# Summing the squares of both RMS norms of a tile on VectorE in fp32, with one TensorE product

### What is the reference?

```python
def rmsnorm(x, gain):
    xf = x.astype(jnp.float32)
    y = xf * lax.rsqrt(jnp.mean(xf * xf, axis=-1, keepdims=True) + EPS)
    return (y * gain.astype(jnp.float32)).astype(x.dtype)
...
    for i in range(DEPTH):
        h = rmsnorm(x, norm_mix_gain[i])
        z = h @ w_in[i]
...
        x = x + y @ w_out[i]
        x = x + conv_ffn(rmsnorm(x, norm_ffn_gain[i]), ffn_w_up[i], ffn_conv_w[i], ffn_w_down[i])
```

### What was edited?

VectorE adds all eight squares one after another into the first square's fp32 slot, and writes only the seventh and last sum as bf16; TensorE does one matmul on it in place of four. The seven additions stand in VectorE's string where the four stood, grouped at those places. The slots of the later squares are released one addition at a time. Of the strings only the start of VectorE's is shown.

```diff
--- before.py
+++ after.py
@@ -31,7 +31,7 @@
 X1_AT = 5
 HT = TT // 2
 Z_BANK = (7, 2)
-SQ_SLOT = (0, 1, 2, 3, 1, 2, 1, 2)
+SQ_SLOT = (0, 1, 2, 3, 1, 2, 3, 1)
 
 _PAR = {}
 _off = 0
@@ -65,7 +65,7 @@
              "j": ("HR", 3), "w": ("RS", 1), "r": ("RR", 4), "f": ("FS", 8), "i": ("FR", 1), "U": ("U", 22), "V": ("V", 22),
              "H": ("HP", 8), "p": ("PGS", 8), "y": ("ZS", 8), "z": ("ZR", 1), "d": ("DER", 7),
              "P": ("PGSL", 16, 7), "Y": ("ZSL", 16, 7), "Z": ("ZRL", 2, 7)}
-DVE_KINDS = {"A": ("MA", 4), "B": ("FA", 4), "h": ("MH", 8), "v": ("IV", 2), "c": ("RC", 3), "s": ("SV", 2), "g": ("SG", 3), "y": ("YS", 2), "k": ("KG", 3),
+DVE_KINDS = {"A": ("MA", 7), "B": ("FA", 7), "h": ("MH", 8), "v": ("IV", 2), "c": ("RC", 3), "s": ("SV", 2), "g": ("SG", 3), "y": ("YS", 2), "k": ("KG", 3),
              "p": ("PM", 3), "R": ("RE", 2), "i": ("IU", 1), "m": ("RM", 1), "n": ("RN", 3), "o": ("RO", 1), "a": ("YH", 3),
              "b": ("YR", 3), "O": ("O", 8), "f": ("FH", 8), "U": ("U", 22), "V": ("V", 22), "D": ("D", 8), "P": ("PP", 8),
              "z": ("ZX", 8), "d": ("DER", 9), "L": ("PPL", 16, 7), "Z": ("ZXL", 16, 7)}
@@ -94,16 +94,16 @@
...
@@ -276,8 +276,8 @@
     hG = fbuf[:, 0:6 * TT].bitcast(F32)
     u16 = rC[:, 0:3 * TT // 2].bitcast(BF16).rearrange("p (c t) -> p c t", c=3)
     sqM, sqF = [w[:].rearrange("p k t -> p (k t)").bitcast(F32).rearrange("p (s t) -> p s t", s=4) for w in (hyM, hyF)]
-    sumM = [sum0[:], hyM[:, 0, :], hyM[:, 6, :], hyM[:, 7, :]]
-    sumF = [kdT[:, 2, :, :].rearrange("p j f -> p (j f)"), hyF[:, 0, :], hyF[:, 6, :], hyF[:, 7, :]]
+    sumM = sum0[:]
+    sumF = kdT[:, 2, :, :].rearrange("p j f -> p (j f)")
     rsF = kdT[:].rearrange("p c j f -> p (c j f)").bitcast(F32)[:, 0:TT]
     kd = Sbf[:].rearrange("p c j v -> p c (j v)")
     y6 = kk[:].bitcast(BF16).rearrange("p (c t) -> p c t", c=6)
@@ -432,10 +432,8 @@
 
         def MN(t, s):
             pst = take(MBANK[t, "MN", 0], s_mrs, 2 * t + 1)
-            for a in range(4):
-                e.wait_ge(s_mad, 4 * t + a + 1)
-                i_ = mm(pst[:], onesD[:], sumM[a], a == 0, a == 3)
-            i_.then_inc(s_mg, 1)
+            e.wait_ge(s_mad, 7 * t + 7)
+            mm(pst[:], onesD[:], sumM, True, True).then_inc(s_mg, 1)
 
         def I(t, n):
             if t == 0 and n in in_first(3):
@@ -572,10 +570,8 @@
 
         def FN(t, s):
             pst = take(FBANK[t, "FN", 0], s_frs, 2 * t + 1)
-            for a in range(4):
-                e.wait_ge(s_fad, 4 * t + a + 1)
-                i_ = mm(pst[:], onesD[:], sumF[a], a == 0, a == 3)
-            i_.then_inc(s_fg, 1)
+            e.wait_ge(s_fad, 7 * t + 7)
+            mm(pst[:], onesD[:], sumF, True, True).then_inc(s_fg, 1)
 
         def U(t, j):
             for a, half in enumerate((1, 0)):
@@ -697,8 +693,8 @@
             l, i = t // NT, t % NT
             if t > 0 and k == 0:
                 e.wait_ge(s_mg, in_last(t - 1))
-            if k in (4, 6):
-                e.wait_ge(s_mad, 4 * t + k // 2)
+            if k > 3:
+                e.wait_ge(s_mad, 7 * t + k - 3)
             i_ = act(sqM[:, SQ_SLOT[k], :], x_res[:, k, tile_slice(t)], AF.Square)
             if t == 0:
                 i_._wait_ge(s_x0[k], 16)
@@ -855,8 +851,8 @@
         def FS(t, k):
             if k == 0:
                 e.wait_ge(s_yhg, 3 * t + 3)
-            if k in (4, 6):
-                e.wait_ge(s_fad, 4 * t + k // 2)
+            if k > 3:
+                e.wait_ge(s_fad, 7 * t + k - 3)
             act(sqF[:, SQ_SLOT[k], :], x_res[:, k, tile_slice(t)], AF.Square)._wait_ge(s_xw, 8 * t + k + 1).then_inc(s_fsq, 1)
 
         def FR(t, s):
@@ -1003,15 +999,15 @@
             if a == 0 and t > 0:
                 e.wait_ge(s_mg, MGI[t - 1, "MN", 0])
             if a > 0:
-                e.wait_ge(s_mad, 4 * t + a)
-            tt(sumM[a], sqM[:, SQ_SLOT[2 * a], :], sqM[:, SQ_SLOT[2 * a + 1], :], ALU.add)._wait_ge(
-                s_msq, 8 * t + 2 * a + 2).then_inc(s_mad, 1)
+                e.wait_ge(s_mad, 7 * t + a)
+            tt(sumM if a == 6 else sqM[:, 0, :], sqM[:, 0, :], sqM[:, SQ_SLOT[a + 1], :], ALU.add)._wait_ge(
+                s_msq, 8 * t + a + 2).then_inc(s_mad, 1)
 
         def FA(t, a):
             if a > 0:
-                e.wait_ge(s_fad, 4 * t + a)
-            tt(sumF[a], sqF[:, SQ_SLOT[2 * a], :], sqF[:, SQ_SLOT[2 * a + 1], :], ALU.add)._wait_ge(
-                s_fsq, 8 * t + 2 * a + 2).then_inc(s_fad, 1)
+                e.wait_ge(s_fad, 7 * t + a)
+            tt(sumF if a == 6 else sqF[:, 0, :], sqF[:, 0, :], sqF[:, SQ_SLOT[a + 1], :], ALU.add)._wait_ge(
+                s_fsq, 8 * t + a + 2).then_inc(s_fad, 1)
 
         def I_V(t, c):
             if t > 0:
```

The beginning of VectorE's string:

```diff
-AAAAhhhdddhddddhhhhdcccgvigvgsdskkAAApAkhhhhypyRhphhhmRnnnoaavabbbccvcOOOOOBBOBOOBffsffffffsUUiVVUUVVUUVVUUVVU
...
+AAAAAAAhhhdddhddddhhhhdcccgvigvgsdskkAAAAApAAkhhhhypyRhphhhmRnnnoaavabbbccvcOOOOOBBBOBBOOBBffsffffffsUUiVVUUVV
...
```

More of the change, by code:

```diff
@@ L96 @@
 DVE_SEQ = """
-AAAAhhhdddhddddhhhhdcccgvigvgsdskkAAApAkhhhhypyRhphhhmRnnnoaavabbbccvcOOOOOBBOBOOBffsffffffsUUiVVUUVVUUVVUUVVU
[L98 to L106, removed]
+AAAAAAAhhhdddhddddhhhhdcccgvigvgsdskkAAAAApAAkhhhhypyRhphhhmRnnnoaavabbbccvcOOOOOBBBOBBOOBBffsffffffsUUiVVUUVV
+UUVVUUVVUVUVUUVUVVUUVUVVUAAAVUUVAAVUAAVUUVVggDgkhDhkpDphhhkDhyyRhhpDRmnDnnoDaababbOOcvOODccOOBvBBBBOOBBsPffPff
+ffffPPPPUUPPVVUUiVVUUVUVVUVsUVUUVVUUVUVVUVUUVVAAAUUVAAVUVAAUUVVDggDkghkpkpDDhhhhyRyhhpDhRmnnDnoDDbaaavbbOOOcOO
+BBBOBBOOBBcvPffffffcffsPPPPUUPPPVVsUUViVUUVVUVUUVVUVUUVVUUVUVVUUVVAAAUVUVUUVAAUVVgDgAAkgpDkkyDhphDRyhhhhhhpRDm
+DnnnoaaabbbOODOcDOOOBcOBBPOvBBcBBvffffffffPPPPiUPPPUVVUUVUVVUUVVUUVVssUUVVUVUVUAUVAAVUVUVUVAAUUVVAAUUVVgDgghkh
+DDphkhhykpDyRphhDRhmnDnnoaabbabcvOODDBOOOcBBOOOBBcvBBPfffPPPPPfffffUUPPVUVsVUUVUVUVVUiUsVVUUVVUUVVUVUUAVAAUAAV
+VUVUVUVAAUUVVgggDkkDkpDyyphhhhRhhhhpDDRamnnnDoaabbbvOOOcDDOcOOBOPOBBBBBBcPPPfffffvfffPPPPUUVUVViUVUVsUUVVUVUUV
+UVVUUVVUsUVVAAAUUVAAVUVUUVVAAUUVVDgggDkkDphhkyyhhhhDhhpDRmpnnDRnoaaabbbvOODDccOOOcOOOBBBPPsvBBBBsPPffffPffPffP
+UUPVUVUVVUUVUVUVUVUVVUVUVUVUUVVUUVViUUVVUVUUVVggDgkkkDDpzzzpyzyzzzzDRmDpnnRnoDaaabbbzOOOBzDDOOOBBOOBBBBPPPffff
+ffffPPPPPUUzVVUUVVzUVUVUVUUVVUVUUVVUUVVUVUVUUVVUUVVzzUUVVDDDDzDzDDDLLLzzLLzLLzLLzLLzLLzzLLLZZZZZZZZZZZZZZZZ
 """
```

### What does the profiler show before the change?

One profiled execution on the slowest core, in us unless ns is written; L12 is line 12 of the kernel. 1 busy time (PEld: TensorE's weight loads), 2 busy tenths in 40 slices (PEclk: granted clock), 3 DMA queues, 4 the chain that ended last, 5 costly groups with the idle time before them and its releaser, 6 DMA issues.

```text
span 1649.1 us, 29289 instructions; the slowest of 8 cores (1641.6 to 1649.1 us)
## 1 busy us (share of the span) xinstructions
PE 1600.9 (97%) x9032; PEld 761.2 (46%) x9032; DVE 1311.5 (80%) x2319; ACT 1095.2 (66%) x2084; POOL 506.8 (31%) x950
## 2 busy tenths in 40 slices
PE   5889999999999999999999999999999999999997
PEld 2434545444444444445444444444544444544445
DVE  4697888778976889778897689867897788878856
ACT  3867786566755676567865768566775666776734
POOL 2212333223332233323333233332333333333230
PEclk9889999999999999999999999999999999999999
DMA  9979989999999999999999999999998999999996
GB/s 164 183 133 142 153 118 187 164 161 152 125 139 167 149 146 128 145 166 152 135 133 158 156 151 133 131 161 153 153 131 120 165 165 152 140 153 168 164 158 167
DMA packets 147859, 248.09 MB, mean 150 GB/s; under 512 B 16000, under 2 KB 53504, under 8 KB 147712
## 3 DMA queue, kind: packets, MB, share of 16 engines
q0 software_dynamic: 137248, 229.04, 94.1%
q1 hardware_dynamic: 10464, 17.18, 3.5%
HBM read 466.76 MB, written 8.39 MB: 288 GB/s over the span
## 4 chain that ended last, share of the span: by engine, by line
PE 92%; DVE 3%; DMA 2%; ACT 1%; issue 1%; POOL 0%; SPq 0%; DVEq 0%; ACTq 0%; POOLq 0%
PE ps_accF L419 44%; PE ps_accM L419 28%; PE ps_po L419 20%; DMA sb_wbf<-w 2%; DVE sb_x_res L962 1%; DVE sb_fbuf L962 1%; DMA sb_x_res<-x 1%; DVE sb_rU L962 0%; DVE sb_hyM L962 0%; DVE ps_po L959 0%; ACT sb_hyM L676 0%; ACT sb_rA L676 0%; ACT sb_hyF L676 0%; DVE sb_Pm L959 0%; ACT sb_rC L676 0%
## 5 line engine op out<-in xcount | busy, mean ns | idle before, releaser
L1252 POOL DMA_DIRECT2D sb_wbf<-w x928 | 495.7, 535 | 1101.3 <-PE ps_accF L419 519.1
L962 DVE SCALAR_TENSOR_TENSOR sb_fbuf<-sb_fbuf,sb_par 128x512 bf16<-128x512 bf16 x704 | 481.3, 745 | 53.9 <-ACT sb_fbuf L676 52.8
L419 PE MATMUL ps_accF<-sb_a_buf,sb_wbf 128*128 128x512 bf16 x1856 | 417.3, 379 | 0.3
L419 PE MATMUL ps_accF<-sb_hyF,sb_wbf 128*128 128x512 bf16 (+1 forms) x1536 | 335.6, 371 | 2.9 <-DMA sb_wbf<-w 2.1
L419 PE MATMUL ps_po<-sb_hyF,sb_wbf 128*128 128x512 bf16 x1408 | 318.3, 379 | 0.0
L419 PE MATMUL ps_accM<-sb_hyM,sb_wbf 128*128 128x512 bf16 x1280 | 299.1, 382 | 4.6 <-DVE sb_hyM L962 2.9
L419 PEld LDWEIGHTS ps_accF<-sb_a_buf,sb_wbf 128*128 128x128 bf16 x1856 | 179.0, 98 | 213.4 <-issue 2.5
L419 PEld LDWEIGHTS ps_accF<-sb_hyF,sb_wbf 128*128 128x128 bf16 x1536 | 149.7, 98 | 170.7 <-issue 6.2
L419 PEld LDWEIGHTS ps_po<-sb_hyF,sb_wbf 128*128 128x128 bf16 x1408 | 137.7, 98 | 166.2 <-issue 0.7
L419 PEld LDWEIGHTS ps_accM<-sb_hyM,sb_wbf 128*128 128x128 bf16 x1280 | 124.6, 98 | 154.9 <-issue 10.5
L676 ACT ACTIVATE sb_fbuf<-sb_fbuf 128x512 bf16<-128x512 bf16 x176 | 109.8, 630 | 112.0 <-DVE sb_fbuf L962 110.8
(11 more groups left out here) (173 smaller groups left out, 1722.9 us busy)
## 6 DMA issues: line engine op xcount, KB each, us to landing
sb_wbf<-w POOLq DMA_DIRECT2D x672, 256.0 KB, 6.4
sb_wbf<-w POOLq DMA_DIRECT2D x128, 192.0 KB, 4.8
sb_wbf<-w POOLq DMA_DIRECT2D x128, 160.0 KB, 4.7
sb_x_res<-x SPq DMA_DIRECT2D x3, 2048.0 KB, 20.3
out<-sb_x_res SPq DMA_DIRECT2D x24, 256.0 KB, 5.9
sb_a_buf<-w POOLq DMA_DIRECT2D x7, 512.0 KB, 13.3
sb_x_res<-x SPq DMA_DIRECT2D x8, 256.0 KB, 7.5
out<-sb_x_res SPq DMA_DIRECT2D x16, 128.0 KB, 2.0
```

Source lines behind the costliest of these rows:

```text
L419: return e.matmul(out, lhsT, rhs, start=start, stop=stop, skip_group_check=skip)
L962: return e.scalar_tensor_tensor(out=out, in0=in0, scalar=scalar, in1=in1, op0=op0, op1=op1)
L1252: e.dma_start(out=wbf[sl][:, 0:n], in_=src).then_inc(s_wld[sl], 16)
```

### What were the times without the change?

| what | value |
|---|---|
| time, median of 3 runs (lowest to highest) | 1650.9 us (1650.32 to 1651.11) |
| the profiled execution's own time; its span on the slowest core | 1650.11 us; 1649.1 us |
| spans of the 8 cores | 1641.6 to 1649.1 us |
| TensorE matmul busy (PE) | 1600.9 us, 97%, 9032 instructions |
| VectorE busy (DVE) | 1311.5 us, 80%, 2319 instructions |
| ScalarE busy (ACT) | 1095.2 us, 66%, 2084 instructions |
| chain of work that ended last, by engine | PE 92%, DVE 3%, DMA 2% |
| granted TensorE clock, mean of the slowest core | 0.991 of full |

### What did the forecast say?

The prediction took TensorE to bound the kernel: 1650.9 us, less 9.7 us of matmuls saved, plus 2.8 us of delay from VectorE's additions, gives 1644.0 us. It predicted 1644.5 us, with a range of 1638.5 to 1652.

### What happened to the run time?

Change in run time: +0.63%.

The changed kernel took 1660.27 us against 1650.89 us before (medians of 5 runs each); the ratio is 1.0063, with a 95% interval of 1.005 to 1.0075. It is slower by 0.6%, outside the predicted range. The profiled execution of after has a span of 1658.2 us on its slowest core.

The account below looks back on a forecast made before the run.

Parts of the forecast that it names:

- That TensorE bounds the kernel: Whole kernel: TensorE is the limit, its matmuls covering 97% of the span and following without gap in the up-projection.
- That 45 x 0.215 = 9.7 us of matmuls lie on the path: Norms on TensorE: of 48 matmuls removed, all but the first mixer norm's three save time, 9.7 us.
- That two of seven tiles lose 1.4 us each, 2.8 us: Mixer sums in the up-projection: two extra additions delay the last product for the down-projection in two tiles, 2.8 us.
- That 33 us of additions fall mostly into idle time: VectorE, 80% busy: 48 more fp32 additions of 0.692 us, 33 us, fall mostly but not all into idle time.
- That the FFN norm has room: FFN norm: last sum ends near 903.94, matmuls start at about 906.21, which leaves room for one addition more.
- The other side that I named: Dense up-projections: VectorE's queue is the limit, seven mixer norms' additions cost 14.5 us, total 1655.7 us; slower by over 0.2%: 0.16.

### Why was the prediction wrong?

The main cause of the slowdown is VectorE's added work in the mixer norm. Its additions stand among the convolution steps of the MLP's up-projection, where VectorE is idle for only 0.5 to 1.2 us in the last 20 to 31 us of each of six passes, and delay the products that the down-projection reads, by 0.9 to 2.0 us a pass (in the first of the six, TensorE waits for the norm's last sum itself, 2.07 us). With the mixer norm's four sums and four products put back, and the FFN norm left as changed, the kernel took 1651.21 us against 1650.56 before; with the FFN norm put back and the mixer norm left as changed it took 1660.69 us. With four sums and one product (three of the sums left out of the mean), three additions that nobody waits for, put at the same places in six passes, raised the time from 1646.92 to 1654.36 us.

**That TensorE bounds the kernel: the step that failed first.** I read it from a busy share of 97% and a TensorE with next to no gap. But the end of the up-projection had two engines at the limit. In the kernel before, in the 19.50 us up to the last product of one pass, TensorE's matmuls were busy for all 19.50 and VectorE for 19.03; only ahead of that did VectorE have room, 66.55 us busy of 82.60 (stretch, length, then busy us of TensorE's matmuls, its weight loads, VectorE, ScalarE and GpSimd; granted clock, DMA share, GB/s):

```profile
332.40:415.00 82.60, 82.60 (x432) 39.38 (x431) 66.55 (x116) 56.68 (x126) 24.53 (x46) 1.00 1.04 156
415.00:434.50 19.50, 19.50 (x92) 8.89 (x91) 19.03 (x35) 15.88 (x37) 6.91 (x13) 1.00 0.86 110
```

The Trainium skill says, in "Perfetto Trace Analysis", section "Identifying the Most-Contended Engine", that the busy share of matmuls is not a good measure of how close a kernel is to roofline, and in "Optimization Strategy" that in some kernels the most contended engine changes over time. This case's trace agrees in this: at 97% busy, taking three of four norm matmuls away bought 3.6 us of about 10, and VectorE filled up only at the end of the up-projection.

**That 45 x 0.215 = 9.7 us of matmuls lie on the path: mis-sized, 3.6 us.** One product in place of four, with VectorE's work unchanged, took 1646.92 us. Of the saving in six mixer norms, 3.9 us, 0.3 came through; at the place looked at it turned into a wait: the same weight loads stood idle for 1.09 us where they had stood 0.40, until VectorE's addition to the residual stream had emptied their bank. The saving at the FFN norms came through in part, 2.3 us over eight passes.

**That two of seven tiles lose 1.4 us each, 2.8 us: a guess, and the costliest miss.** The mechanism was right, its reach was not. All six passes whose sums stand in the up-projection lost 1.5 to 1.8 us each, 9.9 us in the traces. I had seen one tile where a product was already what TensorE waited for, and took the others to have room. They had little. In the pass near 435 us, where the loads had run through, TensorE then waited 1.76 + 0.24 us. In another it waited already between the up-projection and the first load of the down-projection, 1.33 us. Room ahead of one wait was no room, since every step behind the additions in VectorE's queue moved as well: counted from the start of the up-projection, its last product ended 0.9 to 2.0 us later in all six passes.

**That 33 us of additions fall mostly into idle time: right as an average and wrong at the place.** VectorE is idle for a fifth of the span, but not where the string puts the mixer norm's additions; whether they could stand earlier, where VectorE has room, was not tried. At these places 18 additions that wait for nothing cost 7.4 us of the kernel's time, and the 18 of the change, which wait for one another, 9.9 us in the traces.

**That the FFN norm has room: it held for the loss, but the gain is gone too.** Putting back the mixer norm and keeping the FFN norm changed gives 1651.21 us, no gain over before, where one product without the added additions stood at 1646.92: the FFN norm's longer chain took back most of the difference (over eight passes, the stretches that hold the FFN norm gained 2.3 us with one product behind four sums, and with the FFN norm changed they lost 0.1). I had looked at one pass, where 2 us of room lay between the last sum and the product, and taken it for all eight. Even in that pass the gain was lost (0.5 us gained with one product behind four sums, 0.2 lost with the changed norm), and not at the norm's product: one more addition stands ahead of VectorE's addition to the residual stream, which empties the bank of TensorE's next matmuls. They stood idle for 0.17 us before and 0.98 after:

```profile
893.43 0.68 DVE L959 TENSOR_TENSOR sb_hyF<-sb_hyF 128x512 bf16<-128x512 f32 x1
894.03 1.87 DVE L959 TENSOR_TENSOR sb_x_res<-sb_x_res,ps_accM 128x512 f32<-128x512 f32 x3
894.83 2.21 PEld L419 LDWEIGHTS ps_accM<-sb_hyM,sb_wbf 128*128 128x128 bf16 x11 [0.17 <-issue]
```

```profile
900.87 1.49 DVE L955 TENSOR_TENSOR sb_hyF<-sb_hyF 128x512 f32<-128x512 f32 x2
902.27 1.88 DVE L955 TENSOR_TENSOR sb_x_res<-sb_x_res,ps_accM 128x512 f32<-128x512 f32 x3
903.07 1.85 PEld L419 LDWEIGHTS ps_accM<-sb_hyM,sb_wbf 128*128 128x128 bf16 x10 [0.98 <-issue]
```

In the last pass it is the product that waits: the last two additions and the product follow each other, and TensorE waits 1.13 us:

```profile
1492.59 0.69 DVE L955 TENSOR_TENSOR sb_hyF<-sb_hyF 128x512 f32<-128x512 f32 x1 [0.79 <-ACT sb_hyF L672]
1493.39 0.69 DVE L955 TENSOR_TENSOR sb_kdT<-sb_hyF 128x512 bf16<-128x512 f32 x1
...
1494.19 0.10 PEld L419 LDWEIGHTS ps_po<-sb_kdT,sb_onesD 128*128 128x128 bf16 x1 [1.13 <-issue]
```

Before, the first product of that norm did not wait, and only the last of the four waited, 0.20 us for the last sum:

```profile
1482.80 0.10 PEld L419 LDWEIGHTS ps_po<-sb_kdT,sb_onesD 128*128 128x128 bf16 x1
1483.02 0.31 PEld L419 LDWEIGHTS ps_po<-sb_hyF,sb_onesD 128*128 128x128 bf16 x2
1483.53 0.10 PEld L419 LDWEIGHTS ps_po<-sb_hyF,sb_onesD 128*128 128x128 bf16 x1 [0.20 <-issue]
```

Four products had let TensorE work on early sums while the last one was made. With one product behind four sums the wait there was 0.57 us.

The other side that I named, VectorE's queue as the limit in every dense up-projection, was the true one in its mechanism, but its 1655.7 us was still too low, because it credited TensorE's whole saving. With 1650.9 - 3.6 in place of 1650.9 - 9.7 and its 14.5 us for the additions the sum is 1661.8 us, near the 1660.27 measured, and that is in part luck: 14.5 us stood for 21 additions of seven mixer norms, where 18 additions of six cost 9.9 us, and nothing stood for the FFN norm.

What stays open is how the mixer norm's 9.9 us divide between the work of the additions and their waits for each other. The kernel with the spare additions lost 6.6 us in the same stretches; that the other 3.3 us are the waits is an estimate, as no run took the waits away alone.

### What carries over to other kernels?

Work moved from one engine to another is priced at the place where the other engine has to do it, not by its mean busy share: look whether the receiving engine has gaps between the steps that feed the next matmuls. Where two engines take the same time in a stretch, the one that shows no idle time need not be the one that sets the pace, so a saving on it can come out as a wait; a kernel that leaves the work out on one engine and changes nothing on the other shows in one run what the saving is worth. A chain of additions into one buffer costs more than its additions, and several accumulating products that start on early sums can be cheaper than their count says.

### What did the runs show of the hardware that was not expected?

Additions of 512 fp32 columns on VectorE last 0.69 us each, but when nothing waits they start 0.60 to 0.61 us apart, and when each waits on the semaphore of the one ahead of it 0.79 us apart. The Trainium skill states in "VectorE: DVE Perf Modes", section "The DRAIN you can't avoid", that eight copies with a semaphore after each took as long as eight with one after the last. For additions that each wait for the one ahead, the runs here show about 0.18 us more for each wait, and for this kernel the measurement decides. It does not take a read of the last result: two additions of the kernel before, the second of which waits for the first but reads nothing that it wrote, start 0.78 us apart:

```profile
414.98 0.68 DVE L959 TENSOR_TENSOR sb_sum<-sb_hyM 128x512 bf16<-128x512 f32 x1
415.76 0.69 DVE L959 TENSOR_TENSOR sb_hyM<-sb_hyM 128x512 bf16<-128x512 f32 x1
```
